# Keys made token-major, another order of the engines' work between the two feed-forward stages, two more raw slots

## The diff under test

The keys are made in six tiles of 128 tokens by 512 channels, into banks of PSUM. ScalarE squares a tile from PSUM, VectorE sums over each head and multiplies by the inverse norm, and TensorE turns the finished tile (`k_turn`), after which ScalarE and VectorE take high part and rest. The sums by two-column matmuls and the scaling along the tokens for the second half go. The lists of all engines from the end of the first stage to the scores are reordered: `linear_unit(0)` comes before the second half's split, GpSimd scales the first sigmoid before its first weight unit, VectorE splits two more units, TensorE waits for `glu_done` after one more column. Two raw slots (`R_AHEAD`) are added, and the order of raw slots in the second stage is another. In the second stage the order of splits around the silu and of the halves of the output projection is changed too, and the residual is turned half by half.

```diff
-R_PLACE, IN_PLACE = R_TMP + 1, 2
+R_AHEAD, AHEAD = R_TMP + 1, 2
+R_PLACE, IN_PLACE = R_AHEAD + AHEAD, 2
...
 RING = [(U_FFN2 - U_CONV - IN_PLACE + i) % RAW for i in range(RAW)]
-RAW_FIRST = [R_TMP] + RING + [R_H, R_H + 1]
-RAW_CYCLE = [R_TMP, RING[0], RING[1], R_H + 2, RING[2], RING[3], R_H + 3, R_H, R_H + 4, R_H + 1]
+
+RAW_FIRST = [R_TMP, R_AHEAD, R_AHEAD + 1, R_H, RING[0], RING[1], R_H + 1, RING[2], RING[3]]
+RAW_CYCLE = [R_TMP, R_H + 2, R_H + 3, R_AHEAD, R_H + 4, R_AHEAD + 1, R_H, RING[0], RING[1], R_H + 1, RING[2], RING[3]]
...
+        ahead = at(88576, "ahead", [P, AHEAD, UNIT])
...
 
-                    sp.wait_ge(ks["stat"], PAIRS)
+                    sp.wait_ge(ks["sum"], KT)
                     sp.wait_ge(qs["lo"], 1)
+                elif RAW_OF[n] in (R_AHEAD, R_AHEAD + 1):
+                    sp.wait_ge(ln["var"], 1)
...
-            pool.wait_ge(norms["proj"]["acc"], 14)
-            lo_part(U_CONV + 6)
-            lo_part(U_CONV + 7)
-
-            for p in range(PAIRS):
+            def sigmoid_scaled(p):
                 pool.wait_ge(norms["proj"]["along"], 1)
                 pool.wait_ge(sig_done, p + 1)
                 pool.tensor_tensor(tmp[:, p % 2, 0:CONV], tmp[:, p % 2, 0:CONV], along[:, 0, C0:HALF], ALU.mult).then_inc(sig_scaled, 1)
-                lo_part(U_Q + 2 * p)
-                lo_part(U_Q + 2 * p + 1)
-            for n in range(U_V, U_FFN2):
+
+            sigmoid_scaled(0)
+            lo_part(U_Q)
+            lo_part(U_Q + 1)
+            sigmoid_scaled(1)
+            for n in range(U_Q + 2, U_V):
+                lo_part(n)
+            sigmoid_scaled(2)
+            lo_part(U_V)
+            sigmoid_scaled(3)
+            for n in range(U_V + 1, U_FFN2):
...
+            def k_square(b):
+                act.wait_ge(ks["done"], b + 1)
+                if b == 0:
                     act.wait_ge(glu_done, PAIRS)
                 else:
-                    act.wait_ge(ks["stat"], j)
-                nc.scalar.activation(flat(tmp, 0, KEYS), h[:, j, :], ACT.Square).then_inc(ks["sq"], 1)
-
-            def k_columns(j):
-                return slice(S_K + 2 * KT * j, S_K + 2 * KT * (j + 1))
-
-            def k_root(j):
-                act.wait_ge(ks["stat"], j + 1)
-                nc.scalar.activation(sm[:, k_columns(j)], ps[:, 6, 2 * KT * j:2 * KT * (j + 1)], ACT.Sqrt,
-                                     bias=eps_col[:, 0:1]).then_inc(ks["root"], 1)
-
-            def k_spread(j):
-                act.wait_ge(ks["inv"], j + 1)
-                if j == 0:
-                    act.wait_ge(tap_done, PAIRS * (TAPS + 1))
-                else:
-                    act.wait_ge(ks["turn"], j)
-                nc.scalar.activation(spread[:, :].rearrange("p (b c) -> p b c", c=DH),
-                                     sm[:, k_columns(j)].unsqueeze(2).to_broadcast([P, 2 * KT, DH]), ACT.Copy).then_inc(ks["spread"], 1)
-
-            def k_hi(j):
-                act.wait_ge(ks["norm"], j + 1)
-                nc.scalar.activation(kh[:, j, :], h[:, j, :], ACT.Copy).then_inc(ks["hi"], 1)
+                    act.wait_ge(ks["sum"], b)
+                nc.scalar.activation(flat(tmp, 0, ATT), ps[:, K_BANKS[b], :], ACT.Square,
+                                     scale=sm[:, row_column(b):row_column(b) + 1]).then_inc(ks["sq"], 1)
+
+            def k_root(b):
+                act.wait_ge(ks["sum"], b + 1)
+                nc.scalar.activation(sm[:, k_columns(b)], sm[:, k_columns(b)], ACT.Sqrt, bias=eps_col[:, 0:1],
+                                     scale=1.0 / DH).then_inc(ks["root"], 1)
+
+            def k_hi(b):
+                act.wait_ge(ks["turn"], b + 1)
+                nc.scalar.activation(key_out(b, True), key_turned(b), ACT.Copy, scale=consts[:, C_KG:C_KG + 1]).then_inc(ks["hi"], 1)
...
+            def key_sums(b):
+
+                dve.wait_ge(ks["sq"], b + 1)
+                nc.vector.tensor_reduce(sm[:, k_columns(b)], flat(tmp, 0, ATT).rearrange("p (a n) -> p a n", n=DH), AX.X,
+                                        ALU.add).then_inc(ks["sum"], 1)
+
+            def key_norm(b):
+
+                dve.wait_ge(ks["root"], b + 1)
+                nc.vector.reciprocal(sm[:, k_columns(b)], sm[:, k_columns(b)]).then_inc(ks["inv"], 1)
+                dve.wait_ge(ks["inv"], 2 * b + 1)
+                nc.vector.tensor_scalar(sm[:, k_columns(b)], sm[:, k_columns(b)], sm[:, row_column(b):row_column(b) + 1], None,
+                                        ALU.mult).then_inc(ks["inv"], 1)
+                dve.wait_ge(ks["inv"], 2 * b + 2)
+                if b == 0:
+                    dve.wait_ge(hq_turned, 1)
+                if b == 5:
+                    dve.wait_ge(ks["turn"], 1)
+                nc.vector.tensor_tensor(key_tile(b).rearrange("p (a n) -> p a n", n=DH),
+                                        ps[:, K_BANKS[b], :].rearrange("p (a n) -> p a n", n=DH),
+                                        sm[:, k_columns(b)].unsqueeze(2).to_broadcast([P, HEADS, DH]), ALU.mult).then_inc(ks["tok"], 1)
+
+            def key_rest(b):
+                dve.wait_ge(ks["hi"], b + 1)
+                nc.vector.scalar_tensor_tensor(out=key_out(b, False), in0=key_turned(b), scalar=consts[:, C_KG:C_KG + 1],
+                                               in1=key_out(b, True).bitcast(F32), op0=ALU.mult, op1=ALU.subtract).then_inc(ks["lo"], 1)
 
...
-            between = {(0, 4): lambda: inverse("proj", 1), (0, 20): lambda: linear_unit(1), (1, 8): lambda: conv_gate(2),
+            between = {(0, 20): lambda: linear_unit(1), (1, 8): lambda: conv_gate(2),
                        (1, 24): lambda: linear_unit(2), (2, 2): lambda: conv_gate(3), (2, 14): lambda: linear_unit(3),
-                       (3, 2): query_sums, (3, 6): lambda: k_copy(0), (3, 18): query_norm}
+                       (2, 22): lambda: inverse("proj", 1), (3, 4): query_sums, (3, 14): query_norm, (3, 22): lambda: key_sums(0)}
             conv_gate(0)
-            add_squares(dve, "proj", 1)
+            for d in range(4):
+                norm_lo("proj", 1, d)
+            linear_unit(0)
             conv_gate(1)
-            linear_unit(0)
+            lo_part(U_CONV + 6)
+            lo_part(U_CONV + 7)
+            add_squares(dve, "proj", 1, range(1, 4))
+            for d in range(4, DT):
+                norm_lo("proj", 1, d)
+            add_squares(dve, "proj", 1, range(4, DT))
...
+            key_norm(0)
+            key_sums(1)
             dve.wait_ge(qs["turn"], 1)
             nc.vector.tensor_scalar(flat(tmp, 2, ATT), ps[:, 5, :], negqg[:, 0:1], None, ALU.mult).then_inc(qs["gain"], 1)
+            key_norm(1)
+            dve.wait_ge(ln["mean"], 1)
+            nc.vector.tensor_tensor(y[:, :, :], y[:, :, :], ps[:, 7, 0:P].unsqueeze(1).to_broadcast([P, 4, P]), ALU.subtract).then_inc(ln["cent"], 1)
+            key_sums(2)
             dve.wait_ge(qs["hi"], 1)
             nc.vector.tensor_tensor(ql[:, :, :].rearrange("p a n -> p (a n)"), flat(tmp, 2, ATT),
                                     qh[:, :, :].rearrange("p a n -> p (a n)").bitcast(F32), ALU.subtract).then_inc(qs["lo"], 1)
-            k_copy(1)
-            k_inverse(0)
-            dve.wait_ge(ln["mean"], 1)
-            nc.vector.tensor_tensor(y[:, :, :], y[:, :, :], ps[:, 7, 0:P].unsqueeze(1).to_broadcast([P, 4, P]), ALU.subtract).then_inc(ln["cent"], 1)
-            k_norm(0)
-            k_copy(2)
-            k_inverse(1)
-            k_lo(0)
-            k_norm(1)
-            k_copy(3)
+            key_norm(2)
+            key_sums(3)
             dve.wait_ge(ln["root"], 1)
             nc.vector.reciprocal(rstd[:, :], rstd[:, :]).then_inc(ln["inv"], 1)
             dve.wait_ge(ln["inv"], 1)
-            k_inverse(2)
+            key_rest(0)
+            key_norm(3)
+            key_rest(1)
+            key_sums(4)
             for k in range(4):
                 nc.vector.scalar_tensor_tensor(out=y[:, k, :], in0=y[:, k, :], scalar=consts[:, C_LG + k:C_LG + k + 1], in1=rstd[:, :],
                                                op0=ALU.mult, op1=ALU.mult).then_inc(ln["scaled"], 1)
-            k_lo(1)
+            key_norm(4)
+            key_sums(5)
+            key_rest(2)
+            key_norm(5)
+            key_rest(3)
             v_rest(0)
-            k_norm(2)
-            k_inverse(3)
-            k_lo(2)
+            key_rest(4)
+            key_rest(5)
             v_rest(1)
-            k_norm(3)
-            k_lo(3)
+            v_rest(2)
...
-                        if d == 1:
+                        if d == 2:
 
                             pe.wait_ge(down_added, 16 * CHUNKS)
...
                 else:
                     if p >= 2:
                         pe.wait_ge(cg_read, p - 1)
+                    column(bank, u, near).then_inc(cg_done, 1)
+                    if p >= 2:
                         pe.wait_ge(glu_done, p - 1)
-                    column(bank, u, near).then_inc(cg_done, 1)
```

(196 more changed lines are left out.)

219 lines of the change are left out of this document (112 added, 107 removed).

## What the kernel has to compute

```python
D_MODEL, SEQ, ATTN_HEADS, HEAD_DIM, CONV_K, D_FF = 1024, 1024, 8, 64, 31, 2816

def reference(x, ...):
    h = x + 0.5 * swiglu(rms(x, ffn1_norm), ffn1_w_gate, ffn1_w_up, ffn1_w_down)
    u = rms(h, mix_norm) @ w_in
    q, k, v, ca, cg = split(u)                     # 512 columns each
    q = rms(q.reshape(B, S, 8, 64), q_norm)        # a norm for each token and head
    k = rms(k.reshape(B, S, 8, 64), k_norm)
    attn = merged softmax attention of q, k, v over three dilated windows
    conv = silu(layernorm(depthwise_conv(ca * sigmoid(cg)) + conv_b))
    h = h + concatenate([attn, conv]) @ w_out
    return h + 0.5 * swiglu(rms(h, ffn2_norm), ffn2_w_gate, ffn2_w_up, ffn2_w_down)
```

## The kernel as it stood

| | |
|---|---|
| median of 3 runs | 748.78 us |
| profiled execution, time | 748.81 us |
| profiled execution, span of the slowest core (7) | 747.0 us |
| spans of the cores | 742.5 to 747.0 us |
| mean granted TensorE clock of the cores | 0.993 to 0.998 |
| PE, PEld, DVE, ACT, POOL busy | 96%, 92%, 81%, 46%, 7% |
| chain of waits by engine | PE 74%, DVE 13%, DMA 7%, ACT 3% |

### Its profile

One profiled execution on the slowest core, in us unless ns is written; L12 is line 12 of the kernel. 1 busy time (PEld: TensorE's weight loads), 2 busy tenths in 40 slices (PEclk: granted clock), 3 DMA queues, 4 the chain that ended last, 5 costly groups with the idle time before them and its releaser, 6 DMA issues.

```text
span 747.0 us, 11217 instructions; the slowest of 8 cores (742.5 to 747.0 us)
## 1 busy us (share of the span) xinstructions
PE 718.3 (96%) x4284; PEld 683.8 (92%) x4284; DVE 606.7 (81%) x1048; ACT 342.0 (46%) x486; POOL 53.4 (7%) x34
## 2 busy tenths in 40 slices
PE   4999999999999999999999999998999999899987
PEld 4999999999999999999999999988999878678776
DVE  4989898979798897979798897887954559798884
ACT  6853333333232233333232233784434547787772
POOL 0020000000000000000000000017832000000000
PEclk9999999999999999999999999998999999999999
DMA  8512032322233022322222023335531107999990
GB/s 233 177 64 71 31 99 48 106 58 85 85 75 95 30 86 61 108 58 85 86 85 86 29 71 85 114 114 169 157 126 57 48 1 223 317 298 334 323 328 36
DMA packets 32468, 88.53 MB, mean 119 GB/s; under 512 B 3616, under 2 KB 5920, under 8 KB 32416
## 3 DMA queue, kind: packets, MB, share of 16 engines
q1 hardware_dynamic: 32272, 87.46, 38.7%
q10 hardware_dynamic: 144, 0.36, 0.2%
HBM read 87.28 MB, written 0.52 MB: 118 GB/s over the span
## 4 chain that ended last, share of the span: by engine, by line
PE 74%; DVE 13%; DMA 7%; ACT 3%; issue 2%; POOL 1%; SPq 1%; DVEq 0%; ACTq 0%; POOLq 0%
PE ps L1588 24%; PE ps L1590 24%; PE ps L1589 24%; DMA h<-in_stream 6%; DVE ps L1432 3%; DVE acc L544 1%; DVE wl L1069 1%; DVE xl L1088 1%; DMA h<-in_xT 1%; DVE xl L1069 1%; DVE h L1140 1%; PE ps L1803 1%; POOL wl L651 1%; PE ps L1892 1%; DVE kl L1069 1%
## 5 line engine op out<-in xcount | busy, mean ns | idle before, releaser
L1588 PE MATMUL ps<-xoh,bh 128*128 128x352 f32 x604 | 196.1, 325 | 10.7 <-DVE xol L1088 10.7
L1590 PE MATMUL ps<-xoh,bl 128*128 128x352 f32 x604 | 194.9, 323 | 0.0
L1589 PE MATMUL ps<-xol,bh 128*128 128x352 f32 x604 | 194.6, 322 | 0.0
L1588 PEld LDWEIGHTS ps<-xoh,bh 128*128 128x128 f32 x604 | 114.0, 189 | 10.7 <-issue 10.7
L1588 PE MATMUL ps<-kh,bh 128*128 128x352 f32 x376 | 121.5, 323 | 1.4 <-DVE h L1140 1.0
L1589 PE MATMUL ps<-kl,bh 128*128 128x352 f32 x376 | 121.2, 322 | 0.0
L1590 PE MATMUL ps<-kh,bl 128*128 128x352 f32 x376 | 120.9, 322 | 0.0
L1590 PEld LDWEIGHTS ps<-xoh,bl 128*128 128x128 f32 x604 | 114.4, 189 | 0.0
L1589 PEld LDWEIGHTS ps<-xol,bh 128*128 128x128 f32 x604 | 114.2, 189 | 0.0
L1140 DVE SCALAR_TENSOR_TENSOR h<-ps,h 128x352 f32<-128x352 f32 x176 | 84.9, 519 | 15.9 <-PE ps L1590 15.9
L651 POOL TENSOR_TENSOR wl<-wraw,wh 128x1024 fp32r<-128x1024 f32 x18 | 42.7, 2393 | 462.2 <-DVE acc L544 439.3
(11 more groups left out here) (246 smaller groups left out, 1322.4 us busy)
## 6 DMA issues: line engine op xcount, KB each, us to landing
wraw<-in_stream SPq DMA_DIRECT2D x54, 512.0 KB, 5.4
br<-in_stream SPq DMA_DIRECT2D x69, 256.0 KB, 3.5
h<-in_stream SPq DMA_DIRECT2D x31, 512.0 KB, 11.9
br<-in_stream SPq DMA_DIRECT2D x24, 512.0 KB, 4.0
a<-in_stream SPq DMA_DIRECT2D x19, 256.0 KB, 4.4
tmp<-in_stream SPq DMA_DIRECT2D x7, 512.0 KB, 11.2
h<-in_xT SPq DMA_DIRECT2D x8, 352.0 KB, 8.0
out<-hq SPq DMA_DIRECT2D x2, 256.0 KB, 2.0
```

Of the source, the lines that this page charges most:

```text
L1588: nc.tensor.matmul(o, lhs_hi, rhs_hi, start=start, stop=False)
L1589: nc.tensor.matmul(o, lhs_hi, rhs_lo, start=False, stop=False)
L1590: return nc.tensor.matmul(o, lhs_lo, rhs_hi, start=False, stop=stop)
```

## On the chip

Faster: a run takes 0.83% less time than it did.

The changed kernel takes 741.92 us (median), the kernel before 748.69 us on the same chip: a ratio of 0.9917, with a 95% interval from 0.99 to 0.9933, so 6.8 us faster by the medians and 0.8% by the ratio.

The account below looks back on a forecast made before the run. TensorE was taken to bound the kernel up to the first turn of probabilities (about 613 us), the weight stream behind it. 748.8 - 8.4 (ahead of the scores) - 3.0 (slots) = 737.4, taken as 738.5 us, range 733 to 746.

Parts of the forecast that it names:

- the second stage is bound by the stream: Behind the first turn of probabilities (about 613 us): the weight stream bounds; time won earlier and units loaded beforehand add up.
- Two slots bring 3 us: Weight stream: two units come before 617 us instead of after, 1.5 us each, so 3 us won.
- Behind the scores nothing but the slots: Behind the scores: only the two extra slots were given a gain, 3 us; second-stage splits might give a little back.
- 15 us of work and waits leave TensorE's path: TensorE ahead of the scores: waits, lower clock, two-column sums and second-half statistics and scales go, together 15 us.
- 2.8 us of columns come: Keys on TensorE: 144 matmuls of 512 columns instead of 192 of 352, 9% more columns, about 2.8 us added.
- two-column sums of 1.24 us each: TensorE ahead of the scores: four rounds of these sums removed, 5.0 us won.
- the 2.1 us wait: TensorE at 505 us, waiting for GpSimd's and VectorE's first unit: removed, with 2.6 us of lower clock after it.
- the waits of 1.5 and 0.6 us: TensorE near 484 us and for the query: should mostly go, with some 1.9 us of lower clock after the latter.
- The forecast of 8.4 us: Net time won ahead of the scores, after the added columns, waits and slower clock: 8.4 us.
- I expect about 2 us of waiting there and 1 us of slower clock: TensorE at `linear_unit(1)`, still at tap 20 and reached sooner: about 2 us of waiting, 1 us of slower clock added.
- 1 us of waiting for the last keys' turns: Last keys' turns: may wait 1 us for VectorE, which does six tiles in small steps behind the taps.
- the route to a slower kernel by late keys: Before the first score: key handshakes 12 us longer than value tiles cover, clock falls, about 751 us; chance of slower 0.06.

## Review

### Why the prediction was right in sum and wrong in its parts

The main cause of the gain of 6.8 us is the two added raw slots and their new cycle, by which the weight stream of the second feed-forward stage, which bounds the end, runs ahead: its last transfer on the chain of waits lands 7.3 us earlier. The kernel before with nothing but these slots and their cycle added took 0.9947 of its time (744.1 us); the whole change without them took 746.5 us. The token-major keys and the new front, alone, measured 0.9983 with an interval that holds 1, and nearly all that they should have won went into one wait of TensorE, which grew to 9.8 us because GpSimd's weight splits now ran beside VectorE's sums. How the gain of the slots divides between their number and the order of their cycle stays open.

- **That the second stage is bound by the stream, so that early loads and an early start add up:** right for the kernel before and the changed one. From the last transfer on the chain of waits to the end it is 22.8 us before and after, and the last transfer on it lands at 716.89 instead of 724.24 us.
- **Two slots bring 3 us:** too small. The change without them is 0.5% slower than with them, about 4 us, and they alone bring 0.5%. From TensorE's first turn (transposition) of the attention probabilities to its last turn of gated values in the second stage it was 125.4 us before and 122.2 with the slots alone, 123.6 with everything but the slots and 119.9 with the whole change. The forecast counted the two units brought ahead, 1.5 us each. Its 1.5 us came from reading the queue's row at 715.09 us as the last issue; the row merges three, and the 97.5 us up to it hold 62 issues, 1.57 us each. The larger gap is that the new cycle asks first for a slot that the second turn of probabilities frees: the first load after the scores is issued 1.5 us after the first turn of probabilities on its core (611.7 and 613.21 us) instead of 4.7 us after it (612.9 and 617.60 us). From 617.60 to 724.24 us 60 of the stream's 65 units land, 1.78 us each; five more are under way. Two of them, the 3.2 us of quicker start and the 1.2 us by which the turns of the two profiled cores differ make 8.0 us, and the transfer landed 7.3 us earlier. Not all of that is worth time: with the slots alone TensorE was busy without a gap from 660 to 730 us on seven of eight cores and no transfer stood in the chain of waits from 640 us on, so TensorE had become the bound there itself.
- **Behind the scores nothing but the slots:** too small as well. The new orders of heads, output projection and splits shortened the stretch from the first turn of probabilities to the first turn of gated values from 39.1 to 36.2 us. Behind it the stream stands in the chain of waits again, and 1.8 or 1.9 us reach the last turn. In the times they brought the rest from 0.9947 to 0.9928, by the medians 1 us, with intervals that overlap.
- **15 us of work and waits leave TensorE's path, 2.8 us of columns come:** about right, by a sum and not by a run of its own. The two-column sums of 1.24 us each, the 2.1 us wait, the waits of 1.5 and 0.6 us and the low clock behind them are gone from the trace. With GpSimd started later, TensorE reached the first turn of probabilities at 606.3 to 607.0 us instead of 611.6 before, 4.9 us won, although it still waited 1.6 and 3.5 us and ran at a granted clock of 0.57 for 4 us, 1.7 us lost. The forecast of 8.4 us held 4 us for such losses and this run had 6.8, which leaves 7.7 against 8.4. (The terms as written, 15 less 6.8, make 8.2.)
- **"I expect about 2 us of waiting there and 1 us of slower clock"** for the second GLU product (`linear_unit(1)`), which sits behind 20 of VectorE's convolution taps: the step that failed. The place was right, the wait was 9.8 us, and 24 matmuls behind it took 4.5 us instead of 3.1, 1.4 us more. The extra 8.2 us is nearly all of the 8.4 us. The forecast had no term for what taking away GpSimd's wait would do to VectorE. In the kernel before, GpSimd did not touch these weights until VectorE's sums of squares were done; in the change it splits weights at that time, and VectorE's additions of 352 columns took up to 2.73 us instead of 0.52, two splits 4.56 us instead of 2.35. With GpSimd held back until those sums were done, and VectorE's list as in the change, the taps began at 507.0 us instead of 515.6, and the wait was 1.6 us.
- **1 us of waiting for the last keys' turns, and the route to a slower kernel by late keys:** neither came. The waits of TensorE after show no wait for a key tile.

So two errors of opposite sign, 8 us too much ahead of the scores and 3 to 4 us too little behind them, left a sum of 737 to 738.5 us against 741.9 measured. That it came within 3 to 5 us is in part luck: with the error ahead of the scores alone it would have been 8 us off.

### What to carry to other kernels

When a change moves work to GpSimd or takes away a wait between GpSimd and VectorE, price VectorE's instructions by rows in which GpSimd was busy, and look first at those with both inputs in SBUF. A wait that looks like a mere order between two engines may be what keeps them apart in time; here putting it back made the front 4.6 us faster. Where a weight stream bounds the end, look at the slot that its first load asks for: here two buffers of 512 KB each and a cycle that begins with whatever comes free first took 0.5% off the time, where the rework of a whole stage's arithmetic alone showed no difference. And look at the chain of waits again once a bound is moved: with the slots alone no transfer was left in it behind 640 us.

### What the runs showed of the hardware

VectorE and GpSimd hold each other up, but not with every instruction. While GpSimd split weights, VectorE's additions with two inputs in SBUF took 2.47 and 2.73 us instead of 0.52, and a pair of splits 4.56 us instead of 2.35. That is 2.0 to 2.2 us more each time, and one GpSimd split takes 2.3. GpSimd's pairs took 6.01 and 5.69 us instead of 4.67. The taps, which read one input from SBUF and one from PSUM, kept their pace beside GpSimd's split at 517.81. Three rows of VectorE after, of which the last two overlap that split, which ran to 522.48:

```profile
515.59 0.66 DVE L1483 TENSOR_SCALAR ps<-spread,consts 128x128 f32<-128x128 f32 x2
516.16 4.74 DVE L1487 SCALAR_TENSOR_TENSOR ps<-spread,consts,ps 128x128 f32<-128x128 f32 x18
521.17 2.67 DVE L1487 SCALAR_TENSOR_TENSOR ps<-spread,consts,ps 128x128 f32<-128x128 f32 x10
```

Eighteen taps in 4.74 us are 0.26 us each, and ten in 2.67 us are 0.27. The Trainium skill, "SBUF — State Buffer", section "SBUF: two separate sides", states that VectorE and GpSimd share a pair of ports under an exclusive lock: of a VectorE operation with two SBUF inputs and a GpSimd operation that reads SBUF, the one that starts first holds the pair for the whole instruction, and "the other fully blocks". The traces here agree, with the 2.73 us for an addition of 0.52 us, and with the taps, which have one SBUF input and kept their 0.26 us.

TensorE's granted clock was low after the long wait for the second GLU product: it fell to 0.62 in the mean of 512 to 520 us, in which no matmul ran, that is, from 2.4 to 1.2 GHz in that stretch, and matmuls of 286 columns then started 0.24 us apart instead of 0.13. A wait of 9.8 us cost 11.2 us so.
